# The first products of a two-layer decoder trunk: another order of chunks, loads and splits in halves, eight banks, warm-up matmuls

## The edit

Seven things change together. The value chunks DV0 and DV1 come ahead of the key chunk RK, in the loads, the splits and the products. DV0, DV1 and RK are loaded and split in two halves each, and VectorE makes all of their `W_lo` (`ALONE` lists the chunks that GpSimd has no part in). The products of values 0 and 1 are interleaved step by step of the contraction. Values 2 and 3 follow the keys of tiles 0 to 3. Early loads get three more `raw` buffers, which lie in memory that X, `hT_lo` and `hT_hi` use later. The first eight products have a bank each. TensorE runs 28 matmuls on a constant tile while it waits for the first data. ScalarE's and VectorE's orders follow, and the angles for the cosines are made after the first splits.

```diff
-W_NAMES = (["RK", "DV0", "DV1", "RG0", "RG1", "RQ", "XF0", "XF1", "XF2", "RV0", "RV1", "DK0", "DK1", "DQ0", "DQ1", "EV0", "EV1"]
+W_NAMES = (["DV0", "DV1", "RK", "RG0", "RG1", "RQ", "XF0", "XF1", "XF2", "RV0", "RV1", "DK0", "DK1", "DQ0", "DQ1", "EV0", "EV1"]
...
-START = ["RK", "XT0", "DV0", "DV1", "XT1", "XS0", "XS1", "XT2", "XS2", "XT3", "XS3"]
+START = ["DV0", "XT0", "DV1", "RK", "XT1", "XS0", "XS1", "XT2", "XS2", "XT3", "XS3"]
+HALVED = ["DV0", "DV1", "RK"]
 STREAM = START + W_NAMES[3:]
 RI = {n: i for i, n in enumerate(STREAM)}
 LATE = RI["DA0"]
-RAW_AT = [r if r < 4 else (0, 1, 3)[(r - 4) % 3] if r <= RI["XF2"] else (r % 2 if r < LATE else (2, 3, 0, 1, 4, 5)[(r - LATE) % 6])
-          for r in range(len(STREAM))]
+RAW_FIRST = {"DV0": 2, "XT0": 1, "DV1": 3, "RK": 0, "XT1": 6, "XS0": 8, "XS1": 7, "XT2": 1, "XS2": 0, "XT3": 6, "XS3": 3,
+             "RG0": 0, "RG1": 1, "RQ": 3, "XF0": 0, "XF1": 3, "XF2": 1}
+RAW_AT = [RAW_FIRST[n] if n in RAW_FIRST else ((r + 1) % 2 if r < LATE else (2, 3, 0, 1, 4, 5)[(r - LATE) % 6])
+          for r, n in enumerate(STREAM)]
 RAW_BEFORE = [max([q for q in range(r) if RAW_AT[q] == RAW_AT[r]], default=None) for r in range(len(STREAM))]
 RAW_TURN = [sum(RAW_AT[q] == RAW_AT[r] for q in range(r + 1)) for r in range(len(STREAM))]
...
-GEMMS = ([g for k in (0, 2) for g in (("RK", k), ("RK", k + 1), ("DV", k), ("DV", k + 1))]
+GEMMS = ([("DV", 0), ("DV", 1)] + [("RK", t) for t in range(4)] + [("DV", 2), ("DV", 3)]
          + [("RK", t) for t in range(4, T)] + [("RG", t) for t in (6, 7)] + [("RQ", t) for t in (6, 7)]
          + [("Y", d) for d in range(KD)] + [("R", p) for p in range(2)] + [("RV", t) for t in (6, 7)]
          + list(DK_ORDER) + [("DV", t) for t in range(4, T)]
          + [("KV", 7), ("KV", 6), ("Q", 0), ("Q", 1), ("Q", 2)])
 GI = {g: i for i, g in enumerate(GEMMS)}
-GB = 4
+GB, FIRST_BANKS = 4, 8
...
+WARM = 28
-ALONE = ["EV0", "EV1", "OA0", "OA1", "OA2", "OA3", "UA0", "UA1", "DA0", "UA2"] + W_NAMES[WI["Q2"]:]
+ALONE = HALVED + ["EV0", "EV1", "OA0", "OA1", "OA2", "OA3", "UA0", "UA1", "DA0", "UA2"] + W_NAMES[WI["Q2"]:]
 POOL_TURN = [sum(n not in ALONE for n in W_NAMES[:w + 1]) for w in range(len(W_NAMES))]
...
                                                             place("W_lo5", lo_at + 14336, [P, CHUNK], f32r)[:, :]]
         raw23 = place("raw23", v_at, [P, 2, CHUNK])
         raw45 = place("raw45", aside_at, [P, 2, CHUNK])
-        raws = [raw01[:, 0, :], raw01[:, 1, :], raw23[:, 0, :], raw23[:, 1, :], raw45[:, 0, :], raw45[:, 1, :]]
+        raws = [raw01[:, 0, :], raw01[:, 1, :], raw23[:, 0, :], raw23[:, 1, :], raw45[:, 0, :], raw45[:, 1, :],
+                place("raw6", x_at, [P, CHUNK])[:, :], place("raw7", lo_at + 24576, [P, CHUNK])[:, :],
+                place("raw8", hi_at + 24576, [P, CHUNK])[:, :]]
...
                 return ps[:, (2, 3, 0, 7, 1)[n - GI[("KV", 7)]], :]
+            if n < FIRST_BANKS:
+                return ps[:, n, :]
             return ps[:, 6 + n % 2 if beside_scores(n) else n % GB, :]
...
                     sp.wait_ge(acc_done, 4)
                 src = xt_in[int(name[2])] if name[:2] == "XT" else xs_in[int(name[2])] if name[:2] in ("XS", "XF") else w_in[WI[name]]
-                half = 0
-                if name == "XT0":
-                    half = CHUNK // 2
-                    sp.dma_start(raws[RAW_AT[r]][:, 0:half], src[:, 0:half]).then_inc(xt0_half, 16)
+                half = CHUNK // 2
+                if name == "DV0":
+                    sp.dma_start(raws[2][:, 0:half], src[:, 0:half]).then_inc(first_half[0], 16)
+                    sp.dma_start(raws[1][:, 0:half], xt_in[0][:, 0:half]).then_inc(xt0_half, 16)
+                if name in HALVED[1:]:
+                    sp.dma_start(raws[RAW_AT[r]][:, 0:half], src[:, 0:half]).then_inc(first_half[HALVED.index(name)], 16)
+                if name not in HALVED and name != "XT0":
+                    half = 0
                 sp.dma_start(raws[RAW_AT[r]][:, half:CHUNK], src[:, half:CHUNK]).then_inc(raw_full[RAW_AT[r]], 16)
-                if r == 3:
+                if name == "XT1":
                     sp.dma_start(const[:, :], const_in).then_inc(const_full, 16)
             for c in range(2):
...
                 if beside_scores(n):
                     if beside_scores(n - 2):
                         pe.wait_ge(*bank_read(n - 2))
-                elif n >= GB:
-                    pe.wait_ge(*bank_read(n - GB))
+                elif n >= FIRST_BANKS:
+                    pe.wait_ge(*bank_read(n - (GB if n >= FIRST_BANKS + GB else FIRST_BANKS)))
...
             def wide(key, names, first, ks=range(KD), ready=lambda d: None):
                 return project(key, names, 512, lambda d: 512 * d, lambda d: tokens(key[1], d), ks, first, ready)
-            def ret_keys(t):
-                if t > 0:
+            def first_chunk(name, h):
+                if h == 0:
+                    pe.wait_ge(lo_half, HALVED.index(name) + 1)
+                else:
+                    chunk(name)
+            def ret_keys(t, ready=lambda d: None):
+                if t >= 2:
                     pe.wait_ge(xt_lo, KD * (t // 2 + 1))
-                project(("RK", t), ("RK",), 256, lambda d: 256 * d, lambda d: tokens(t, d), first=t == 0,
-                        ready=lambda d: t == 0 and pe.wait_ge(xt_lo, d + 1))
-            for k in (0, 2):
-                ret_keys(k)
-                ret_keys(k + 1)
-                for t in (k, k + 1):
-                    wide(("DV", t), ("DV0", "DV1"), t == 0)
+                project(("RK", t), ("RK",), 256, lambda d: 256 * d, lambda d: tokens(t, d), ready=ready)
+            pe.wait_ge(warm_ready, 1)
+            for _ in range(WARM):
+                mm(ps[:, FIRST_BANKS - 1, 0:P], ropeA[:, :], ropeA[:, :], start=True, stop=True)
+            for d in range(KD):
+                if d % 2 == 0:
+                    first_chunk("DV%d" % (d // 4), d // 2 % 2)
+                pe.wait_ge(xt_lo, d + 1)
+                for t in (0, 1):
+                    wide(("DV", t), ("DV0", "DV1"), False, range(d, d + 1))
+            ret_keys(0, lambda d: d % 4 == 0 and first_chunk("RK", d // 4))
+            for t in range(1, 4):
+                ret_keys(t)
+            for t in (2, 3):
+                wide(("DV", t), ("DV0", "DV1"), False)
             for t in range(4, T):
                 ret_keys(t)
             wide(("RG", 6), ("RG0", "RG1"), True, range(KD // 2))
...
                     act.wait_ge(*CHUNK_USED[W_NAMES[W_BEFORE[w]]])
                 A(W_hi_of[W_AT[w]], src, ACT.Copy).then_inc(w_hi, 1)
-            def turn_hi(k):
+            def split_half(name, h):
+                w, c = WI[name], slice(CHUNK // 2 * h, CHUNK // 2 * (h + 1))
+                if h == 0:
+                    act.wait_ge(first_half[HALVED.index(name)], 16)
+                else:
+                    raw_wait(act, name)
+                A(W_hi_of[W_AT[w]][:, c], raws[RAW_AT[RI[name]]][:, c], ACT.Copy).then_inc(w_hi if h else hi_half, 1)
+            def turn_hi(k, ds=range(KD)):
                 src = raws[RAW_AT[RI["XT%d" % k]]]
-                for d in range(KD):
+                if k == 3:
+                    act.wait_ge(xs_sq, 1)
+                for d in ds:
                     if k == 0 and d == 0:
                         act.wait_ge(xt0_half, 16)
                     elif d == (KD // 2 if k == 0 else 0):
...
             act.wait_ge(half_ready, 1)
             A(es[:, 0:1], neghalf[:, 0:1], ACT.Sin)
-            split("RK")
+            split_half("DV0", 0)
             act.wait_ge(param_full, 16)
-            turn_hi(0)
+            turn_hi(0, range(KD // 2))
+            split_half("DV0", 1)
+            turn_hi(0, range(KD // 2, KD))
+            split_half("DV1", 0)
+            split_half("DV1", 1)
             act.wait_ge(ang_ready, 1)
             A(sinR[:, :, :], ang[:, :, 0:HALF_R], ACT.Sin)
             A(sinD[:, :, :], ang[:, :, HALF_R:], ACT.Sin)
             A(cosR[:, :, :], nn[:, :, 0:HALF_R], ACT.Sin)
             A(cosD[:, :, :], nn[:, :, HALF_R:], ACT.Sin).then_inc(trig_ready, 1)
-            split("DV0")
-            split("DV1")
+            split_half("RK", 0)
+            split_half("RK", 1)
             act.dma_start(gnB[:, :], gn_in).then_inc(gn_full, 16)
             turn_hi(1)
             mean_square(0)
-            mean_square(1)
+            act.wait_ge(w_lo_dve, WI["DV0"] + 1)
+            act.wait_ge(rs_ready, 1)
+            dil_values(0)
+            dil_values(1)
             ret_rows(("RK", 0))
             ret_rows(("RK", 1))
-            act.wait_ge(w_lo_dve, WI["DV0"] + 1)
-            act.wait_ge(w_lo_pool, WI["DV0"] + 1)
-            dil_values(0)
+            mean_square(1)
             turn_hi(2)
-            dil_values(1)
             ret_rows(("RK", 2))
             mean_square(2)
             ret_rows(("RK", 3))
...
```

(31 more changed lines are left out.)

## The computation

```python
D_MODEL, SEQ, DEPTH, HEAD_DIM = 1024, 1024, 2, 64
RET_HEADS, RET_QK_DIM, RET_V_DIM = 4, 64, 128
DIL_HEADS, DIL_PATTERNS = 8, ((128, 1), (512, 4), (2048, 16))
SWA_Q_HEADS, SWA_KV_HEADS, SWA_WINDOW = 16, 4, 128
...
def even_mixer(h, positions, w_in, w_out, gn_gain, q_gain, k_gain):
    proj = h @ w_in
    cuts = [int(c) for c in np.cumsum(EVEN_SPLITS)[:-1]]
    rq, rk, rv, rg, dq, dk, dv = jnp.split(proj, cuts, axis=-1)
    rq = rope(to_heads(rq, RET_HEADS), positions, RET_QK_DIM, RET_THETA)
    rk = rope(to_heads(rk, RET_HEADS), positions, RET_QK_DIM, RET_THETA) * (RET_QK_DIM ** -0.5)
    ro = retention(rq, rk, to_heads(rv, RET_HEADS))
    mu = jnp.mean(ro, axis=-1, keepdims=True)
    var = jnp.mean(jnp.square(ro - mu), axis=-1, keepdims=True)
    ro = (ro - mu) * lax.rsqrt(var + EPS) * gn_gain.astype(jnp.float32)[None, :, None, :]
    ra = jax.nn.silu(rg.astype(jnp.float32)) * from_heads(ro)
    dq = rope(rmsnorm(to_heads(dq, DIL_HEADS), q_gain), positions, ROPE_DIMS, ROPE_THETA)
    dk = rope(rmsnorm(to_heads(dk, DIL_HEADS), k_gain), positions, ROPE_DIMS, ROPE_THETA)
    da = from_heads(dilated_attention(dq, dk, to_heads(dv, DIL_HEADS).astype(jnp.float32)))
    mixed = jnp.concatenate([ra, da], axis=-1).astype(h.dtype)
    return mixed @ w_out
...
def reference(x, positions, norm_mix, norm_mlp, mlp_w_up, mlp_w_down, hyb_w_in, hyb_w_out,
              ret_gn_gain, dil_q_gain, dil_k_gain, swa_w_qkv, swa_b_qkv, swa_w_out,
              swa_q_gain, swa_k_gain, swa_sinks):
    for layer in range(DEPTH):
        i = layer // 2
        h = rmsnorm(x, norm_mix[layer])
        if layer % 2 == 0:
            x = x + even_mixer(h, positions, hyb_w_in[i], hyb_w_out[i], ret_gn_gain[i],
                               dil_q_gain[i], dil_k_gain[i])
        else:
            x = x + swa_mixer(h, positions, swa_w_qkv[i], swa_b_qkv[i], swa_w_out[i],
                              swa_q_gain[i], swa_k_gain[i], swa_sinks[i])
        h = rmsnorm(x, norm_mlp[layer])
        x = x + sq_relu_mlp(h, mlp_w_up[layer], mlp_w_down[layer])
    return x
```

## Where the time went without the edit

| | before |
|---|---|
| time, median of 3 runs | 591.67 us (591.66 to 592.18) |
| span of the profiled execution (slowest core) | 590.1 us |
| TensorE matmul busy | 563.6 us, 95% |
| VectorE busy | 402.2 us, 68% |
| ScalarE busy | 317.0 us, 54% |
| GpSimd busy | 184.8 us, 31% |
| in the first 16 us: TensorE busy, moved by DMA | 1.66 us, 247 GB/s |
| from 16 to 100 us: TensorE busy | 81.77 of 84 us |

### Its profile

The page is one execution under the profiler, slowest core; times in us unless marked ns, Lnnn a source line. Parts: engine busy times, 40 slices in busy tenths (PEclk is TensorE's granted clock), DMA queues, the critical chain, the costliest instruction groups (busy, mean ns, idle before and its releaser), DMA issues.

```text
span 590.1 us, 8558 instructions; the slowest of 8 cores (586.7 to 590.1 us)
## 1 busy us (share of the span) xinstructions
PE 563.6 (95%) x3416; PEld 472.6 (80%) x3416; DVE 402.2 (68%) x611; ACT 317.0 (54%) x380; POOL 184.8 (31%) x98
## 2 busy tenths in 40 slices
PE   0999999999999999999999999999999999999996
PEld 0979899888887678878888888888788786888875
DVE  6666835827965755487764446874487888989884
ACT  5684475331535565346453544553453776777762
POOL 2403796222442000003675466665512100000000
PEclk9999999999999999999999999999999999999999
DMA  8876552512061402949965646766512447999990
GB/s 236 301 224 221 212 207 83 207 61 83 1 213 65 151 3 77 316 140 318 338 234 215 209 149 214 266 227 222 205 71 108 144 155 243 315 331 343 342 335 37
DMA packets 17030, 115.42 MB, mean 196 GB/s; under 512 B 2016, under 2 KB 2272, under 8 KB 3552
## 3 DMA queue, kind: packets, MB, share of 16 engines
q1 hardware_dynamic: 15552, 108.98, 54.5%
q10 hardware_dynamic: 1440, 5.90, 2.8%
HBM read 114.35 MB, written 0.52 MB: 195 GB/s over the span
## 4 chain that ended last, share of the span: by engine, by line
PE 75%; DMA 8%; DVE 7%; POOL 5%; ACT 3%; issue 2%; SPq 1%; ACTq 0%; DVEq 0%
PE ps L448 17%; PE ps L450 16%; PE ps L449 16%; PE ps L818 9%; DMA raw<-w_in 6%; PE ps L817 4%; DVE W_lo L1422 3%; POOL W_lo L2025 2%; PE ps L700 2%; PE ps L673 1%; PE ps L685 1%; PE ps L814 1%; DMA raw<-xs_in 1%; PE ps L898 1%; PE ps L507 1%
## 5 line engine op out<-in xcount | busy, mean ns | idle before, releaser
L1422 DVE TENSOR_TENSOR W_lo<-raw,W_hi 128x1280 fp32r<-128x1280 f32 (+1 forms) x95 | 196.1, 2078 | 68.1 <-ACT W_hi L1040 67.9
L1040 ACT ACTIVATE W_hi<-raw 128x2048 fp32r<-128x2048 f32 x95 | 179.4, 1909 | 57.6 <-DMA raw<-w_in 37.5
L2025 POOL TENSOR_TENSOR W_lo<-raw,W_hi 128x768 fp32r<-128x768 f32 x47 | 137.5, 2943 | 179.4 <-ACT W_hi L1040 179.4
L448 PE MATMUL ps<-W_hi,hT_hi 128*128 128x512 f32 (+1 forms) x256 | 94.4, 369 | 16.2 <-DVE hT_lo L1430 14.3
L449 PE MATMUL ps<-W_lo,hT_hi 128*128 128x512 f32 (+1 forms) x256 | 92.2, 360 | 0.0
L450 PE MATMUL ps<-W_hi,hT_lo 128*128 128x512 f32 (+1 forms) x256 | 92.1, 360 | 0.0
L818 PE MATMUL ps<-H_both,W_hi 128*128 128x512 f32 x224 | 79.9, 396 | 0.0
L448 PE MATMUL ps<-W_hi,a_hi 128*128 128x512 f32 x192 | 75.5, 393 | 1.7 <-DVE a_lo L1805 0.9
L450 PE MATMUL ps<-W_hi,a_lo 128*128 128x512 f32 x192 | 74.8, 389 | 0.0
L449 PE MATMUL ps<-W_lo,a_hi 128*128 128x512 f32 x192 | 74.7, 389 | 0.0
L448 PEld LDWEIGHTS ps<-W_hi,hT_hi 128*128 128x128 f32 x256 | 49.3, 193 | 25.2 <-issue 18.8
(11 more groups left out here) (225 smaller groups left out, 894.6 us busy)
## 6 DMA issues: line engine op xcount, KB each, us to landing
raw<-w_in SPq DMA_DIRECT2D x92, 1024.0 KB, 6.9
raw<-xs_in SPq DMA_DIRECT2D x7, 1024.0 KB, 7.6
raw<-xt_in SPq DMA_DIRECT2D x3, 1024.0 KB, 7.6
nlm<-nlm_in ACTq DMA_DIRECT2D x2, 1024.0 KB, 7.5
gB<-gains_in ACTq DMA_DIRECT2D x3, 512.0 KB, 4.0
raw<-xt_in SPq DMA_DIRECT2D x2, 512.0 KB, 9.2
X<-xs_in ACTq DMA_DIRECT2D x1, 1024.0 KB, 9.9
bias<-bias_in ACTq DMA_DIRECT2D x1, 768.0 KB, 5.9
```

The lines of the kernel that those rows point to most:

```text
L448: mm(o, a[0], b[0], start=first, stop=False)
L1040: A(W_hi_of[W_AT[w]], src, ACT.Copy).then_inc(w_hi, 1)
L1422: E.tensor_tensor(W_lo_of[s][:, c], raws[RAW_AT[RI[name]]][:, c], W_hi_of[s][:, c].bitcast(f32), ALU.subtract).then_inc(w_lo_dve, 1)
L2025: E.tensor_tensor(W_lo_of[s][:, c], raws[RAW_AT[RI[name]]][:, c], W_hi_of[s][:, c].bitcast(f32), ALU.subtract).then_inc(w_lo_pool, 1)
```

## Forecast, written ahead of the run

It took TensorE, hardly pausing once started, to bound the kernel: a lead of 8.2 us, less some 2 to 3 us of waiting for GpSimd's chain, gave 591.7 - 6.1 = 585.6 us, range 582.0 to 589.0.

## On the chip

Change in run time: +0.73%.

The changed kernel takes 596.16 us (median of 4, 595.47 to 596.69) against 591.72 us before: a ratio of 1.0073, 95% interval 1.0061 to 1.0086. It is 0.7% slower where 1% faster was forecast. The profiled execution spans 594.3 us on its slowest core.

The account below looks back on a forecast made before the run.

Parts of the forecast that it names:

- a lead of 8.2 us for TensorE: At the start: two key tiles end near 26.3 us, where before the third key tile starts at 34.5; 8.2 us ahead.
- TensorE pauses little before the change: Whole kernel: once started TensorE hardly pauses, so only time brought forward at the start, and what helpers let through, counts.
- the warm-up spares 2.0 us: First 20 matmuls: they run at one per 0.22 us instead of 0.12, costing 2.0 us that warm-up matmuls should spare.
- GpSimd's chain of the own rows starts at 55.7 us: After VectorE's rotations of earlier tiles: GpSimd's chain starts at about 55.7 us instead of 61.98, 6.3 us earlier.
- the estimate's 3.3 us a megabyte: Early loads: one megabyte arrives in about 3.3 us, from two pieces three apart reaching ScalarE 10.1 us apart.
- the second value chunk's 15.5: Early loads: the second value chunk reaches ScalarE at 15.5 us instead of 18.87, moved up by the key chunk.
- TensorE would wait 2 to 3 us: At GpSimd's chain of own rows: TensorE waits some 2 to 3 us for it, leaving a net gain near 6.
- later stages simply shift: After GpSimd's chain: later stages should only move in time; no size of their own was given.
- The strongest way to the other side: Reordered loads bring gate chunk or rotations no earlier, GpSimd's chain starts 1 to 2 us later: 593 us; slower 0.05.

## Afterwards

### Why the prediction was wrong

The forecast was 585.6 us, from a lead of 8.2 us for TensorE, of which 6 should survive. Measured were 596.16 us, 4.4 us more than before.

The main cause of the slowdown: the table that gives each early load its buffer sends XF1, the second piece of the input as a right operand, into the buffer of the query chunk RQ, and the third piece, XF2, into that of the second gate chunk RG1. Before it was the other way round. GpSimd splits RG1 first and RQ second, so XF1's load is issued at 71.47 us instead of 68.80, together with XF2's, and takes 7.2 us instead of 5.1. ScalarE, which works in order, stands in front of XF1 until 78.65 us (73.90 before). It reads the gate out of its bank only afterwards; TensorE waits 2.8 us for that bank, and its granted clock is 0.58 in the 4 us that follow. GpSimd waits 4.3 us for XF1's high part and begins to rotate the own queries at 88.15 us instead of 84.11. ScalarE reads the third of the state products Y, which waits for both, 4.0 us later. With nothing but these two buffers exchanged the kernel took 591.49 us, a ratio to the kernel before of 1.0002 (0.9987 to 1.0017). Which of the two paths, TensorE's or GpSimd's, ends last was not tried, nor is it known why the load took 2 us more: on four of the eight cores it took 4.7 to 4.9 us although both loads were issued together there too.

Step by step:

- That TensorE pauses little before the change and that the gain had to come from the start: right as far as it goes. The first product moved from 14.35 to 9.21 us.
- That the lead would be 8.2 us: the mechanism was right, and the size 1.7 us too large. When TensorE begins the keys of tile 4 it is 6.5 us ahead. The second value chunk's first low half was late, a wait of 1.3 us at 16.5 us that the sum did not have, and the values of tiles 0 and 1 ended near 22.2 us, not 20.6.
- That the warm-up spares 2.0 us: in the changed kernel the first products do run at 0.23 us for 512 columns. What that is worth is not settled: without the warm-up the kernel took 597.13 us, a ratio of 1.0103 (1.0086 to 1.0119) beside 1.0073 (1.0061 to 1.0086), so 1 to 1.8 us more, and a load that came 2.2 us later is mixed into that profile.
- That GpSimd's chain of the own rows starts at 55.7 us, 6.3 us earlier: this is the step that failed for the expected gain. It starts at 60.41, 1.6 us earlier. In front of it lie VectorE's rotations and splits of x. The first of those rotations waits for the mean squares of XS0, the first row-wise piece of x, and XS0, now issued ten microseconds earlier and in flight beside more loads, reached ScalarE at 28.24 us where before it was 25.91; the first rotation began at 33.86 against 34.39. By the estimate's 3.3 us a megabyte, three megabytes behind the second value chunk's 15.5, XS0 would have come near 25.4, so its lateness is some 2.8 of the 4.7 us that the start of GpSimd's chain was off. For the rest, VectorE's steps between, no working was written down. From then on the chain took nearly as long as before (26.6 us to GpSimd's first rotation against 27.6), so TensorE waited 3.7 us for the last piece of x at 54.3 us, and its granted clock behind that was 0.52 until 60 us. The lead of 6.5 us was down to 0.2 us at the first gate product.
- That TensorE would wait 2 to 3 us for GpSimd's part of the second gate chunk, RG1, for a net gain near 6: the place was right in kind, but all of the lead went, not a third. When VectorE made the last piece of x earlier, with the two buffers exchanged as well, the wait for it and the lower clock vanished and TensorE waited 3.4 us for RG1's low part instead; the time was 592.39 us, a ratio of 1.0012 (1.0001 to 1.0024). GpSimd's chain started at 60.37 us in that kernel, as in the changed one. A lead of TensorE is worth nothing here as long as that chain starts at 60 us.
- That later stages simply shift: right. In eight profiled executions 496.5 to 499.2 us passed between ScalarE's reading of the third Y and the end of the span.
- What no step of the sum had is the buffer of XF1. The diff showed it: the new table gives it number 3, the number of RQ. The sum followed the new buffers up to the first gate chunk and took the rest as unchanged. The strongest way to the other side, a chain of GpSimd that starts 1 to 2 us later, at 593 us, was given 1 in 20. It named an engine that was late, but the chain started 1.6 us earlier and was held up only at XF1, and the loads that it blamed were others.

What the chain is worth: with two splits of 4.9 us taken from GpSimd and given to VectorE the changed kernel, with buffers exchanged and the last piece of x earlier, took 589.36 us (0.9952, 0.9935 to 0.9968), and the kernel before with that edit alone 589.78 us (0.9970, 0.9957 to 0.9984). In either kernel that brought more than the whole head start of TensorE, which with the buffers exchanged brought nothing (1.0002). The chain itself became 2.0 us shorter, not 4.9, since VectorE's longer splits held up GpSimd's rotations for 2.8 us longer than its shorter ones had.

Left open, besides the two points on XF1: how much a still earlier start of VectorE's rotations would bring, by an earlier XS0; it wasn't tried. Nor was a warm-up that reaches up to the first product of the kernel before.

### What to carry to other kernels

A busy TensorE does not say that TensorE sets the pace: ahead of a point where it needs what a chain of other engines makes, a head start only turns into a wait. Find the first such point and ask what starts that chain, before you count TensorE's savings. When a ring of load buffers is dealt anew, write down for every load, not only the first ones, which piece must be used up before it, and in which order the engines use those pieces; an engine that works in order passes a late load on to work that has nothing to do with it.

### What the runs showed of the hardware

- A wait does not always cost TensorE its clock. After 3.74 us and 2.80 us of waiting in the changed kernel the granted clock went down to 0.50 (ahead of the second stood four transposes, 0.6 us of work); after 3.36 us of waiting for RG1 in the kernel whose last piece of transposed input was made earlier it stayed at 1.00 (windows of that kernel's TensorE: 3.4 us with 0.04 us busy, then 4.8 us at full pace):

```profile
63.80:67.20 3.40, 0.04 (x2) 1.00 0.02 10
67.20:72.00 4.80, 4.80 (x21) 1.00 0.50 183
```

- The granted clock of a profile can read full speed where products come at the lower rate. In the kernel before it reads 1.00 from 14.35 to 18.5 us, and the products of 256 columns are 0.21 us apart, against 0.12 later; with warm-up matmuls ahead the same stretch reads 0.50 at the same 0.21 us.
- Small operations of GpSimd (0.46 to 0.74 us alone) took 1.7 to 2.8 us beside VectorE's splits of 2048 columns, so moving 4.9 us of splits from GpSimd to VectorE shortened GpSimd's chain by 2.0 us only.
- The time of a 1 MB load differs from core to core in one execution. With two loads issued within 0.8 us on every core, the first reached ScalarE 4.7 to 4.9 us behind its issue on four cores and 6.4 to 7.3 us on the other four; on the slowest core the first 2.5 us moved nothing.
